# The first layer modulated a quarter at a time, its first four projection groups summed in step

### Which function is being tuned?

```python
sh, sc, ... = split(silu(c) @ w_ada[0] + b_ada[0])   # six rows of 1024
h = layer_norm(x) * (1 + sc) + sh                    # 256 x 1024
proj = h @ w_in[0] + b_in[0]                         # pooling, convolution, two attentions, gates
...
```

### Which lines change?

A modulation piece of the first four now holds 256 shift features and the 256 scale features that belong to them, as two transfers of 1 MB. The list loads `ada` 0, `in` 0, `ada` 1, `in` 1, `ada` 2, `ada` 3, and only then the remaining constants and `in` 2. The plain transpose is copied to `UT`; after each piece ScalarE and VectorE modulate one chunk each of it in place. The four groups of `in` 0 and 1 are held open in four banks, set to zero by a product with a tile of zeros, and get the products of two chunks at a time. The wait of TensorE for the remaining constants moves to the rotation behind `in` 3.

```diff
     for n in range(FIRST_STEPS):
-        out.append(("ada",) + MOD_STEPS[n][:2])
+        out.append(("ada", 0, n))
+        if n < 2:
+            out.append(("in", 0, n))
     for l in range(2):
-        for j in range(5):
+        for j in range(0 if l else 2, 5):
             add("in", l, j)
...
 
-            summed = [0]
+            summed = [FIRST_STEPS]
+
+            def first_modulation(n):
+
+                g = ("ada", 0, n, "x")
+                bank = take(pe, g, n % 2)
+                pe.wait_ge(acc_ready, n + 1)
+                for q in range(4):
+                    x = mm(bank[:, q:q + 1], acc[:, n % 2, q * P:q * P + P], C("ones", 0, 1), True, True)
+                finish(x, g)
+                released[("ada", 0, n)] = (acc_ready, n + 1)
 
...
                     turn(("u", l), XN, xn_ready, 4 * l)
-                    modulation(FIRST_STEPS)
-                    turn_evicted(("u", l))
-                    pe.wait_ge(rest_loaded, 16 * NREST)
+                    groups = [("in", 0, j, q) for j in range(2) for q in range(2)]
+                    held = {}
+
+                    def part(n, i):
+
+                        g = groups[i]
+                        pe.wait_ge(quarter_ready, 2 * n + 2)
+                        w, col = wview(g[0:3]), g[3] * N
+                        for c in range(2):
+                            for k in (2 * n, 2 * n + 1):
+                                x = mm(held[g][:, c * N:c * N + N], w[:, k, col + c * P:col + c * P + P], UT[:, k, :],
+                                       False, k + c == KC)
+                        if n == 3:
+                            finish(x, g)
+                            if g[3]:
+                                release(g[0:3], g)
+
+                    pe.wait_ge(first_zeros, 1)
+                    for g in groups:
+                        held[g] = take(pe, g)
+                        mm(held[g], zero, C("ones", 0, 1).to_broadcast([P, 512]), True, False)
+                    first_modulation(0)
+                    for i in (0, 1):
+                        part(0, i)
+                    first_modulation(1)
+                    for n, i in ((1, 0), (1, 1), (0, 2), (0, 3), (1, 2), (1, 3)):
+                        part(n, i)
+                    first_modulation(2)
+                    for i in range(3):
+                        part(2, i)
+                    first_modulation(3)
+                    part(2, 3)
+                    for i in range(4):
+                        part(3, i)
                 else:
                     first_pieces(("u", l), "in", l, XN, xn_ready, 4 * l + 2)
-                for j in range(2 * l, 5):
+                for j in range(2, 5):
                     w = wview(("in", l, j))
...
 
-            def first_shares():
-
-                for n in range(FIRST_STEPS):
-                    L, j, _ = MOD_STEPS[n]
-                    w = piece(act, ("ada", L, j)).rearrange("p (k n) -> p k n", n=512)
-                    if n >= 2:
-                        act.wait_ge(acc_ready, n - 1)
-                    A(share[:, n % 2, :], w[:, KC - 1, :], ACT.Copy, scale=cact[:, KC - 1:KC]).then_inc(share_ready, 1)
+            def first_share(n):
+
+                w = piece(act, ("ada", 0, n)).rearrange("p (k n) -> p k n", n=512)
+                if n >= 2:
+                    act.wait_ge(acc_ready, n - 1)
+                A(share[:, n % 2, :], w[:, KC - 1, :], ACT.Copy, scale=cact[:, KC - 1:KC]).then_inc(share_ready, 1)
+
+            def first_quarter(n):
+
+                wait_evicted(act, ("ada", 0, n, "x"))
+                k = 2 * n
+                A(UT[:, k, :], UT[:, k, :], ACT.Identity, bias=modc[:, 0, k:k + 1], scale=modc[:, 0, 8 + k:9 + k])\
+                    .then_inc(quarter_ready, 1)
 
...
                     norm_std(0, 1)
-                    first_shares()
-                    act.wait_ge(rest_loaded, 16 * NREST)
-                    wait_evicted(act, ("ada", l, 3, "x"))
-                    modulate(("u", l), UT, l, 0)
+                    first_share(0)
+                    for c2 in range(KC // 2):
+                        copied(("u", 0, c2), UT[:, 2 * c2:2 * c2 + 2, :].rearrange("p c n -> p (c n)"))
+                    wait_evicted(act, ("u", 0, 3))
+                    for n in range(FIRST_STEPS):
+                        if n:
+                            first_share(n)
+                        first_quarter(n)
                     act.wait_ge(angle_ready, 1)
...
 
+            def first_quarter(n):
+
+                w = piece(dve, ("ada", 0, n)).rearrange("p (k n) -> p k n", n=512)
+                dst = acc[:, n % 2, :]
+                dve.wait_ge(share_ready, n + 1)
+                link(V.scalar_tensor_tensor(out=dst, in0=w[:, 0, :], scalar=cact[:, 0:1], in1=share[:, n % 2, :],
+                                            op0=ALU.mult, op1=ALU.add))
+                for k in range(1, KC - 1):
+                    x = V.scalar_tensor_tensor(out=dst, in0=w[:, k, :], scalar=cact[:, k:k + 1], in1=dst,
+                                               op0=ALU.mult, op1=ALU.add)
+                    if k < KC - 2:
+                        link(x)
+                x.then_inc(acc_ready, 1)
+                g = ("ada", 0, n, "x")
+                bank = filled(dve, g)
+                for i in range(2):
+                    at = 8 * i + 2 * n
+                    x = V.scalar_tensor_tensor(out=modc[:, 0, at:at + 2], in0=bank[:, 2 * i:2 * i + 2], scalar=float(i),
+                                               in1=S("bada0", at, 2), op0=ALU.add, op1=ALU.add)
+                emptied(x, g)
+                wait_evicted(dve, g)
+                wait_evicted(dve, ("u", 0, n))
+                k = 2 * n + 1
+                V.tensor_scalar(UT[:, k, :], UT[:, k, :], modc[:, 0, 8 + k:9 + k], modc[:, 0, k:k + 1], ALU.mult, ALU.add)\
+                    .then_inc(quarter_ready, 1)
+
             def mod_step(n):
...
                 dst = acc[:, n % 2, :]
-                own = KC - 1 if n < FIRST_STEPS else KC
-                if n < FIRST_STEPS:
-                    dve.wait_ge(share_ready, n + 1)
-                    link(V.scalar_tensor_tensor(out=dst, in0=w[:, 0, :], scalar=cact[:, c0:c0 + 1], in1=share[:, n % 2, :],
-                                                op0=ALU.mult, op1=ALU.add))
-                else:
-                    link(V.tensor_scalar(dst, w[:, 0, :], cact[:, c0:c0 + 1], None, ALU.mult))
-                for k in range(1, own):
+                link(V.tensor_scalar(dst, w[:, 0, :], cact[:, c0:c0 + 1], None, ALU.mult))
+                for k in range(1, KC):
                     x = V.scalar_tensor_tensor(out=dst, in0=w[:, k, :], scalar=cact[:, c0 + k:c0 + k + 1],
                                                in1=dst, op0=ALU.mult, op1=ALU.add)
-                    if k < own - 1:
+                    if k < KC - 1:
                         link(x)
...
                 if l == 0:
+                    V.memset(zero, 0.0).then_inc(first_zeros, 1)
                     for t in range(TT):
                         norm_plain(t, XN)
                     for n in range(FIRST_STEPS):
-                        mod_step(n)
-                    mod_evict(FIRST_STEPS)
-                    wait_evicted(dve, ("ada", l, 3, "x"))
-                    modulate(("u", l), UT, l, 0)
+                        first_quarter(n)
                     rotary_angles()
...
                 s, use = place[key]
-                if key == ("in", 0, 0):
+                if key == ("in", 0, 2):
                     sp.dma_start(const[:, CONST_FIRST:], a["const"][:, CONST_FIRST:]).then_inc(rest_loaded, 16)
...
                                      a["hy_ffn_w_out_2"][0][:, dr * 2 * D:dr * 2 * D + 2 * D]).then_inc(slot_full[s], 16)
+                    continue
+                if kind == "ada" and l == 0 and j < FIRST_STEPS:
+                    both = ring[:, s, :].rearrange("p (k i n) -> p k i n", i=2, n=N)
+                    for i in range(2):
+                        sp.dma_start(both[:, :, i, :], rows(a["w_ada"][0])[:, :, i * D + j * N:i * D + j * N + N])\
+                            .then_inc(slot_full[s], 16)
                     continue
```

More of the change, by code:

```diff
@@ L232, in plan_pieces @@
         if key is not None:
-            uses[s] += {"stage": 0, "ffo": 2}.get(key[0], 1)
+            uses[s] += 2 if key[0] == "ffo" or key[0:2] == ("ada", 0) and key[2] < FIRST_STEPS else key[0] != "stage"
             place[key] = (s, uses[s])
@@ L313, in build @@
         share = view(1024, 2, 512)
+        zero = view(2048, P)
         XW = view(0, TT, D)
@@ L375, in build @@
         share_ready = sem("first_share_ready")
+        quarter_ready = sem("first_quarter_ready")
+        first_zeros = sem("first_zeros_ready")
         slot_full = [sem(f"slot_full{i}") for i in range(SLOTS)]
@@ L635, in turn @@
             def turn(name, src, ready=None, count=0, by4=False):
```

(7 more changed lines are left out.)

### Where does the old version spend its time?

How to read it: one execution, slowest core, us unless ns; L and a number is a source line. 1 busy time by engine, 2 the same in 40 slices (tenths; PEclk the granted TensorE clock), 3 DMA queues, 4 the chain that set the end, 5 groups by cost and what they waited for, 6 DMA issues and landing times.

```text
span 2592.9 us, 26363 instructions
## 1 busy us (share of the span) xinstructions
PE 2373.5 (92%) x10600; PEld 1417.9 (55%) x10600; DVE 915.5 (35%) x1991; ACT 359.9 (14%) x712; POOL 31.5 (1%) x54
## 2 busy tenths in 40 slices
PE   4999999989899999989997998898889979988986
PEld 4878698448678686456653333333367533333332
DVE  4244555444544455142544111111145531111113
ACT  1111111001121110000351111111100011111111
POOL 1000000002000000000000000000000000000000
PEclk9999999989899999989997999999989979999998
DMA  9444877736257587541042999999864249999995
GB/s 366 174 147 173 313 254 283 290 130 220 89 183 271 217 319 276 210 146 49 1 171 106 404 429 429 429 428 428 365 248 181 107 178 410 428 428 428 428 429 247
DMA packets 156723, 700.90 MB, mean 270 GB/s; under 512 B 5984, under 2 KB 7264, under 8 KB 131040
## 3 DMA queue, kind: packets, MB, share of 16 engines
q1 hardware_dynamic: 154064, 690.30, 67.5%
q0 software_dynamic: 2304, 8.39, 0.9%
q10 hardware_dynamic: 272, 1.05, 0.1%
HBM read 694.47 MB, written 5.24 MB: 270 GB/s over the span
## 4 chain that ended last, share of the span: by engine, by line
PE 72%; DMA 19%; DVE 4%; ACT 2%; SPq 1%; issue 1%; DVEq 0%; ACTq 0%
PE banks L604 71%; DMA ring<-in_exp_w_down_dram 18%; DMA ring<-in_w_in_dram 1%; SPq L2510 1%; DVE bn L1698 1%; DVE X L1719 0%; DVE X L1722 0%; ACT arena L1506 0%; PE banks L730 0%; SPq L2442 0%; DMA XN<-in_ctx_dram 0%; DVE arena L2067 0%; ACT arena L1478 0%; ACT arena L1358 0%; ACT UT L1320 0%
## 5 line engine op out<-in xcount | busy, mean ns | idle before, releaser
L604 PE MATMUL banks<-ring,arena 128*64 128x512 f32 (+3 forms) x3840 | 992.6, 589 | 75.6 <-DMA ring<-in_exp_w_down_dram 26.4
L604 PE MATMUL banks<-UT,ring 128*128 128x256 f32 (+1 forms) x3568 | 725.8, 362 | 9.0 <-DMA ring<-in_w_in_dram 4.3
L604 PEld LDWEIGHTS banks<-ring,arena 128*64 128x64 f32 (+1 forms) x3840 | 369.8, 148 | 664.3 <-issue 618.0
L604 PEld LDWEIGHTS banks<-UT,ring 128*128 128x128 f32 x3568 | 617.7, 192 | 93.7 <-issue 20.2
L2066 DVE TENSOR_TENSOR arena<-arena,banks 128x512 f32<-128x512 f32 x32 | 34.0, 1063 | 662.2 <-PE banks L604 662.2
L1648 DVE SCALAR_TENSOR_TENSOR acc<-ring,cact,acc 128x512 f32<-128x512 f32 x304 | 230.8, 759 | 10.8
L1478 ACT ACTIVATE arena<-banks 128x512 f32<-128x512 f32 (+1 forms) x128 | 84.4, 659 | 803.5 <-PE banks L604 764.4
L604 PE MATMUL banks<-arena 64*128 64x512 f32 (+5 forms) x768 | 149.6, 439 | 6.0 <-ACT arena L1358 3.2
L604 PEld LDWEIGHTS banks<-arena 64*128 64x128 f32 (+2 forms) x768 | 72.8, 173 | 85.1 <-issue 69.2
L604 PE MATMUL banks<-arena,ring 128*128 128x256 f32 x336 | 83.4, 379 | 0.0
L604 PEld LDWEIGHTS banks<-const,acc 128*128 128x128 f32 x432 | 66.3, 222 | 21.8 <-issue 12.6
(11 more groups left out here) (232 smaller groups left out, 1334.3 us busy)
## 6 DMA issues: line engine op xcount, KB each, us to landing
ring<-in_exp_w_gate_dram SPq DMA_DIRECT2D x64, 2048.0 KB, 22.2
ring<-in_exp_w_up_dram SPq DMA_DIRECT2D x64, 2048.0 KB, 25.3
ring<-in_exp_w_down_dram SPq DMA_DIRECT2D x64, 2048.0 KB, 17.1
ring<-in_w_in_dram SPq DMA_DIRECT2D x26, 2048.0 KB, 14.1
ring<-in_w_ada_dram SPq DMA_DIRECT2D x24, 2048.0 KB, 9.2
ring<-in_mod_w_dram SPq DMA_DIRECT2D x24, 2048.0 KB, 8.2
ring<-in_w_up_dram SPq DMA_DIRECT2D x16, 2048.0 KB, 8.0
ring<-in_w_down_dram SPq DMA_DIRECT2D x16, 2048.0 KB, 8.1
```

Of the source, the lines that this page charges most:

```text
L604: return nc.tensor.matmul(o, lhs, rhs, start=start, stop=stop)
```

### How fast was the old version?

| | |
|---|---|
| time, median of 3 | 2588.53 us |
| the profiled execution | 2594.92 us, its span 2592.9 us |
| TensorE busy | 2373.5 us, 92% of the span |
| VectorE, ScalarE busy | 915.5 us (35%), 359.9 us (14%) |
| granted TensorE clock, mean | 0.971 |
| 2 MB pieces | `w_ada` 9.2 us, `w_in` 14.1 us from issue to landing (median) |
| rate of the DMA engines | 270 GB/s over the span, 428 in the slices where the experts' weights are loaded |
| chain that ended last | PE 72%, DMA 19%, DVE 4% |

### What was predicted before the run?

TensorE was taken to bound the kernel from 44.86 us, after a nearly idle lead. The fourth group's end moving from 74.4 to 66.5 us gains 8 us, passed on one to one: 2580.5 us, range 2575 to 2588.

### Did it help?

The edit hardly moved the run time (-0.42%).

| | before | after |
|---|---|---|
| time, median | 2592.39 us (6 runs, 2588.47 to 2595.26) | 2582.28 us (6 runs, 2577.00 to 2583.42) |
| ratio to before, 95% interval | | 0.9958 [0.9944, 0.9972] |
| span of the profiled execution | 2592.9 us | 2581.1 us |
| granted TensorE clock, mean | 0.971 | 0.971 |
| fourth projection group evicted from | 74.36 us | 67.33 us |

What follows compares the result with a forecast made beforehand.

Steps and rivals of the forecast that it cites:

- Everything ahead of the first product is a lead, bound by the sums and the loads: Before 44.86 us TensorE is nearly idle; the change works only there.
- A piece with runs half as long takes 5.9 us: Loads at the entry: 5.9 us estimated per modulation piece with halved memory runs, against 5.4 us between pieces before.
- The second quarter (counted from zero, the prediction's quarter one) at 36.5 us: Modulated transpose at the entry: quarter one ready at 36.5 us, with modulation pieces landing at 16, 27.5, 39 and 45.
- 24 products in a row take 10.3 us and 1.9 for the start, and hold up the third sum to 48.7: TensorE after quarter one: 10.3 us plus 1.9 holds it to 48.7, past the third sum at 45.
- The last quarter (quarter three) at 59.6 us, 16 products left, the end at 66.5: End of the four groups: fourth sum at 57, quarter three at 59.6, then 16 products, 6.9 us, to 66.5.
- A gain of 8 us at the fourth group: End of the fourth projection group: 74.4 before less 66.5 after, 8 us.
- It reaches the end one to one: From the fourth group to the program's end: whatever the group's end moves by should reach the end in full.
- The way to the slow side, TensorE at half its pace all along: Entry: 24 products take 20.5 us, groups end near 89, 2603 us; chance 0.10 for slower by over 0.3%.

Runs made afterwards that it cites:

- second comparison: The changed kernel itself, unaltered, measured again against more executions of the kernel before: 2581.98 us (5 runs) against 2593.76 us (9 runs), ratio 0.9961.

### Why was the prediction right in direction and range, and short in size?

The main cause: the change puts 44 of the 64 products of the first four groups ahead of the fourth modulation, and four more beside the writing of the last quarter, into the time in which the modulation pieces land and are summed, where TensorE had stood idle. The kernel ran 10.1 us faster in the medians (2582.28 against 2592.39 us, ratio 0.9958 [0.9944, 0.9972]) and 11.8 us in a second comparison (0.9961 [0.9948, 0.9975]). With the same loads and the same quarters, but all products after the last quarter, the fourth group was evicted from 86.02 us instead of 67.33 (74.36 before the change), and the kernel took 2602.26 us, 8.9 more than before the change. With eight products of zeros that hold up the end of the groups to 73.36 us, 1.0 ahead of the kernel before, the time was 2591.86 us, within 1.5 of it.

Step by step:

- *Everything ahead of the first product is a lead, bound by the sums and the loads.* Right. Before, the first product came at 44.86 us. Loading the remaining constants later, alone, moved the fourth group by only 1.5 us (72.86 against 74.36), since the modulation is then the next wait. (The end of the fourth group before stands in the prediction as 74.2 and as 74.4; the trace has 74.36.)
- *A piece with runs half as long takes 5.9 us.* Close. A modulation piece and a projection piece together took 38.60 - 27.15 = 11.45 us, both ends behind a wait for the load, against an assumed 5.9 + 5.4 = 11.3. In 20 to 30 us the loads moved 366 GB/s after and 393 before. The Trainium skill, "DMA: Bandwidth & Descriptors", section "Why small descriptors are slow (HBM only)", names a fixed overhead of each packet as one of two reasons why small descriptors are slow; the trace agrees in direction, 366 against 393 GB/s.
- *The second quarter (counted from zero, the prediction's quarter one) at 36.5 us.* Measured: the first product behind it at 36.33.
- *24 products in a row take 10.3 us and 1.9 for the start, and hold up the third sum to 48.7.* The mechanism is right: the sum was done at 44.9 and TensorE took it at 49.1. The start was mis-sized: the products took 13.17 us, so the start cost 2.9, as the granted clock was at half from 31.3 to 41.5 us, after TensorE had been idle from 29.2. With five products of zeros in that gap the clock stayed at 1.00, the same 24 took 10.63 us and the fourth group came 3.5 us earlier. The Trainium skill, "TensorE: Matmul & The Clock Gate", section "What's actually happening" in Part 1, says that "the default state is throttled, and activity releases the throttle"; the filled gap agrees, 1.00 against a mean of 0.57 in 30 to 42 us.
- *The last quarter (quarter three) at 59.6 us, 16 products left, the end at 66.5.* Measured 59.5 for the quarter and 67.33 for the eviction. Four products of the quarter before stood behind the fourth modulation and ran past 59.5, which the sum had left out. That the quarter came on time is in part luck: the sum before it ended at 57.4 us instead of 57, and the way from a sum to its quarter, priced at 2.8 us and entered here as 2.6, took 2.1, as the modulation's products took 1.02 us at full clock against 1.84 before.
- *A gain of 8 us at the fourth group.* 7.0 us in the first profile and 8.0 in the second.
- *It reaches the end one to one.* Shown up to 1127 us, not behind it. The context load was issued 6.7 and 8.2 us earlier in the two profiles of the changed kernel, for 7.0 and 8.0 at the entry. Behind that one execution differs from the next by more than the gain: the rest of the program took 1460 to 1469 us over eight profiled executions, mostly by how long TensorE waited for one load of 1 MB (4.0 to 8.5 us, 4.0 and 6.3 in the same changed kernel) and by the products right behind it (14.05 us at full clock, 17.09 with the clock at half for part of them). So of the 11.8 us between the first two profiles, 6.7 were there when the load was issued, and 5.1 came behind it (1465.5 against 1460.4). In the medians the kernels follow the entry only to within about 4 us: with the entry 7.0 to 8.0 us earlier the time fell by 10.1 and 11.8, with the gap filled by zeros and the entry 10.6 earlier by 9.0, and with all products last and the entry 11.7 later it rose by 8.9, where the interval ends at 11.4. A gain of 8 us lies within both intervals of the changed kernel, which begin at 7.3 and 6.5 us; that both medians lie 2 to 4 us above it stays open. The granted clock does not explain it as far as it is listed: from run to run the time goes with its mean (the changed kernel took 2577.0 us at 0.974 and 2589.01 at 0.970), but over all runs that list it (36 before, 11 after) the mean is 0.972 for both kernels.
- *The way to the slow side, TensorE at half its pace all along.* It did not happen: from 41.5 us on the clock was granted in full for the rest of the four groups. With all products last it was at half from 29.7 to 60.4 us.

The predicted 2580.5 us is 1.8 below the measured median, with a range that holds it; part of that closeness is luck: the kernel before came out at 2592.39 us in the comparison, 3.9 above the 2588.53 that the prediction started from, and the predicted gain of 8 us is 2 to 4 short of the medians, which offsets a part of that.

### What carries over to other kernels?

Where the matrix engine is busy later and idle at the start, as here, look for work that can move into the idle time: split the reduction along the axis in which its operand becomes ready, hold the sums open, and check with the products put last whether it was the overlap that paid (here 8.9 us lost in place of 10.1 won). Count what a long run of products delays on its own engine: here the third modulation's sum waited 4.2 us behind products that were not urgent. A gain of a third of a per cent at the entry is read in the trace at the place where it arises; behind a wait that scatters by 4.5 us, single executions say nothing of it.

### What did the runs show of the hardware that was not expected?

The same 1 MB load, issued at the same place of the program, kept TensorE waiting for 4.0 to 8.5 us over eight executions of six kernels, and for 4.0 and 6.3 in two of one kernel.

The granted clock is listed as 1.00 for the first 30 us, and in the kernel before for the whole entry, but the instructions say otherwise. Eight transposes of the changed kernel, at the start, in a stretch listed at full clock, and in one listed at half (0.50 in 1121 to 1123 us):

```profile
14.56 1.94 PE L661 MATMUL banks<-const,XN 128*128 128x128 f32 x8 [14.56 <-DVE XN L1787]
...
1115.39 1.07 PE L661 MATMUL banks<-const,X 128*128 128x128 f32 x8
1120.73 1.97 PE L661 MATMUL banks<-const,X 128*128 128x128 f32 x8 [4.27 <-DVE X L1798]
```

1.94 us at the start is the duration of the slow stretch: by this TensorE began at the lower of its two levels (1.2 GHz, not 2.4), whatever the column says. The same would explain why the first group of the kernel before took 1.9 us longer than the others: the eight instructions of its last modulation took 1.84 us at 38.76, against 0.95 at 23.52 in the changed kernel, under a column that reads 1.00 for both.

Five products that add zeros, put into TensorE's idle gap ahead of 24 products, 4.5 us that compute nothing, bought 2.5 us in those 24 (10.63 against 13.17). A gain in the time could not be seen: 2584.41 us, against 2582.28 without them.
